# A later projection and norm of the second token tile, another order of the sample's steps, and first gather buffers in another slot

### What is the reference?

```python
h = rms_norm(xp, g_norm_mix)
qa, ka, va, qb, kb, vb, gb, ld, ga, gbr = mixer_inputs(h, pos, w_in, ...)
ya = windowed_attention(...); yb = gated_linear_attention(...)      # and new states
m = sigmoid(ga) * (ya @ w_branch_a) + sigmoid(gbr) * (yb @ w_branch_b)
x = x + m @ w_out                                                   # output projection
h = rms_norm(x, g_norm_ffn)
q = (h @ w_q).reshape(rows, 8, 2, 64)
s = einsum('thcd,hcnd->thcn', q, sub_keys)                          # scores, 128 keys a half
sv, si = top_k(s, 16)
cand = sv[:, :, 0, :, None] + sv[:, :, 1, None, :]                  # 256 sums
fv, fpos = top_k(cand, 16); eidx = expert numbers of fpos           # 16 experts of 16384
wts = softmax(fv)
act = gelu(einsum('thkd,td->thk', u[eidx], h))
x = x + einsum('thk,thkd->td', wts * act, v[eidx])
y = rms_norm(x, g_norm_final)
```

### What does the change do?

Buffers: the first gathers go to two buffers laid in ring slot 0 (free once `pqC` has read it) instead of two in the slots of the first gate weights; the two buffers that were lent from step 4 to 24 are gone, and so is the wait of the weights `wq1b` on them, which now go to slot 5 after `wB1`. Two buffers (5 and 6) are in the queue from the start and not from gather 29, and buffers 4 and 7 join at 57 and not at 34. The output projection of B moves from steps 21 to 24 to steps 38 to 47, its squares from 55 to 89, and its norm, transposes, high and low rows behind them. In C's chain the key transposes come ahead of `sqC`, the state updates are split around the steps of the chain, all eight second gates come after `psC` (five of them ahead of `list0`, three behind), and the copy of the scores waits for the first state's store alone.

```diff
-    jobs += [("cza", "v"), ("czb", "v"), ("o0", "v"), ("mTq", "a"), ("o1", "v"), ("woC", "v"), ("us0.0", "v"),
-             ("us0.1", "v"), ("sqC", "a"), ("ybT0", "v"), ("ybT1", "v"), ("hTC", "v"), (f"gr{SECOND_GATES[0]}", "a"),
-             ("us1.0", "v"), ("us1.1", "v"), ("kk0", "v"), ("kk1", "v"), ("pqC", "a"), ("pqTC", "a"), ("psC", "a")]
-    jobs += [(f"gr{m}", "a") for m in SECOND_GATES[1:6]] + [("list0", "x")]
-    jobs += [(f"gr{m}", "a") for m in SECOND_GATES[6:8]]
+    jobs += [("cza", "v"), ("czb", "v"), ("o0", "v"), ("mTq", "a"), ("o1", "v"), ("woC", "v"), ("kk0", "v"), ("kk1", "v"),
+             ("sqC", "a"), ("us0.0", "v"), ("us0.1", "v"), ("hTC", "h"), ("ybT0", "v"), ("ybT1", "v"), ("pqC", "a"),
+             ("us1.0", "v"), ("pqTC", "a"), ("us1.1", "v"), ("psC", "a")]
+    jobs += [(f"gr{m}", "a") for m in SECOND_GATES[0:5]] + [("list0", "x")]
+    jobs += [(f"gr{m}", "a") for m in SECOND_GATES[5:8]]
...
-         ("wo1", 5, "o2"), ("wq0", 6, "o1"), ("wq1", 0, "woC"), ("wo0b", 3, "za7"), ("wq1b", 0, "lent")]
+         ("wo1", 5, "o2"), ("wq0", 6, "o1"), ("wq1", 0, "woC"), ("wo0b", 3, "za7"), ("wq1b", 5, "wB1")]
...
-NB = 12
-OPENS = {0: (0, 1, 2, 3), 4: (10, 11), 16: (8, 9), 29: (5, 6), 34: (4, 7)}
-CLOSES = {24: (10, 11)}
+NB = 10
+OPENS = {0: (5, 6, 0, 1), 4: (2, 3), 16: (8, 9), LAST_OPENED: (4, 7)}
...
-NORM_AT, HIGH_AT, LOW_AT = (27, 58), (28, 66), (30, 74)
+SECOND_AT = 89
+NORM_AT, HIGH_AT, LOW_AT = (27, SECOND_AT + 2), (28, SECOND_AT + 6), (30, SECOND_AT + 10)
+QUARTERS_AT = (80, SECOND_AT + 13)
...
-SECOND_PIECES = ((21, 21), (22, 22), (23, 23), (24, 24))
-for _i, (_b, _drain) in enumerate(zip((6, 5, 3, 7), (28, 29, 29, 31))):
+SECOND_PIECES = ((38, 39), (40, 41), (43, 44), (46, 47))
+for _i, (_b, _drain) in enumerate(zip((4, 5, 4, 5), (41, 43, 46, 49))):
...
-        (uv5, uv6), _ = place(t_at[2], ("uv5", [P, 2 * D]), ("uv6", [P, 2 * D]))
+        (uv5, uv6), _ = place(ring_at, ("uv5", [P, 2 * D]), ("uv6", [P, 2 * D]))
...
                 if q == 0:
 
+                    pool.wait_ge(filled, AT["pqC"] + 1)
+                if q == 2:
+
                     pool.wait_ge(filled, AT["gr3"] + 1)
-                if q == 2:
+                if q == 4:
 
                     pool.wait_ge(filled, AT["gr7"] + 1)
...
-            act.wait_ge(mixer_out, 16 * N_MIX_OUT)
+            act.wait_ge(first_state_out, 16)
             copy(sc[:, 0].rearrange("r h n -> r (h n)"), drains("psC"), "psC")
```

More of the change, by code:

```diff
@@ L140 @@
 AT = {name: i for i, (name, _) in enumerate(JOBS)}
-DRAINS = {k: [n for n, e in JOBS if e == k] for k in "vax"}
-ORDINAL = {n: i + 1 for e in "vax" for i, n in enumerate(DRAINS[e])}
+DRAINS = {k: [n for n, e in JOBS if e == k] for k in "vaxh"}
+ORDINAL = {n: i + 1 for e in "vaxh" for i, n in enumerate(DRAINS[e])}
 DRAINER = dict(JOBS)
@@ L153 @@
 GROUPS = 32
+LAST_OPENED = 57
 N_UNITS = 9
@@ L166, in buffer_order @@
     for q in range(NQ):
-        queue = list(OPENS.get(q, ())) + [s for s in queue if s not in CLOSES.get(q, ())]
+        queue = list(OPENS.get(q, ())) + queue
         order.append(queue[0])
@@ L178, in slot_of @@
     return ORDER_OF_BUFFERS[q]
-LENT = max(q for q in range(NQ) if slot_of(q) > 9)
 USES = [sum(slot_of(p) == slot_of(q) for p in range(q + 1)) for q in range(NQ)]
@@ L250 @@
          ("pq1", "a", 19, 20, 3), ("ps1", "a", 20, 20, 7), ("la1", "v", 24, 24, 2), ("lb1", "v", 37, 37, 5)]
-SECOND_PIECES = ((21, 21), (22, 22), (23, 23), (24, 24))
-for _i, (_b, _drain) in enumerate(zip((6, 5, 3, 7), (28, 29, 29, 31))):
+SECOND_PIECES = ((38, 39), (40, 41), (43, 44), (46, 47))
+for _i, (_b, _drain) in enumerate(zip((4, 5, 4, 5), (41, 43, 46, 49))):
     WORK += [(f"wB{_i}", "b", SECOND_PIECES[_i][1], _drain, _b)]
-WORK += [("hB0", "a", 59, 59, 5), ("hB1", "a", 60, 60, 4), ("pq2", "a", 33, 34, 5), ("ps2", "a", 35, 36, 5),
+WORK += [("hB0", "a", SECOND_AT + 3, SECOND_AT + 3, 5), ("hB1", "a", SECOND_AT + 4, SECOND_AT + 4, 4), ("pq2", "a", 33, 34, 5), ("ps2", "a", 35, 36, 5),
          ("fq0", "a", 36, 37, 4)]
@@ L392, in hybrid_step @@
         hl = (hla, hlb)
-        (uv10, uv11), _ = place(ring_at, ("uv10", [P, 2 * D]), ("uv11", [P, 2 * D]))
-        uv = (uv0, uv1, uv2, uv3, uv4, uv5, uv6, uv7, uv8, uv9, uv10, uv11)
+        uv = (uv0, uv1, uv2, uv3, uv4, uv5, uv6, uv7, uv8, uv9)
         xq = (h2[:, 0, :].rearrange("p (q e) -> p q e", q=4), h2[:, 1, :].rearrange("p (q e) -> p q e", q=4),
@@ L416, in hybrid_step @@
                                                                                 "e8_landed", "gffn_landed"))
-        mixer_out = sem("mixer_out")
+        mixer_out, first_state_out = sem("mixer_out"), sem("first_state_out")
         cache_copied = sem("cache_copied")
@@ L422, in hybrid_step @@
         filled = sem("bank_filled")
-        drained = {"v": sem("bank_drained_v"), "a": sem("bank_drained_a"), "x": sem("list_drained")}
+        drained = {"v": sem("bank_drained_v"), "a": sem("bank_drained_a"), "x": sem("list_drained"),
+                   "h": sem("sample_rows_drained")}
         v_step = sem("v_step")
@@ L456, in hybrid_step @@
         half_scored = sem("half_scored")
-        N_SMALL_IN, N_CACHE_IN, N_MIX_OUT = 2, 4, 8
+        N_SMALL_IN, N_CACHE_IN, N_MIX_OUT = 2, 4, 7
         def take(eng, job):
@@ L527, in _ @@
             for unit, i, last in UNITS:
-                if last == "lent":
+                if unit == "wq1b":
                     sp.wait_ge(mixer_out, 16 * N_MIX_OUT)
                     sp.dma_start(gffn[:, :], g_ffn[0:1, :].broadcast_to([P, D])).then_inc(gffn_landed, 16)
-                    sp.wait_ge(combined, LENT + 1)
-                elif last in WORK_AT:
+                if last in WORK_AT:
                     sp.wait_ge(work_filled, WORK_AT[last] + 1)
@@ L567, in _ @@
                                      st[:, 4, p, :]).then_inc(mixer_out, 16)
-                    need(sp, "us1.1")
-                    for p in range(2):
+                    for p, out in enumerate((first_state_out, mixer_out)):
+                        need(sp, f"us{p}.1")
                         sp.dma_start(ns_sample[0, :, 2 * p:2 * p + 2].rearrange("b h d e -> (h d) b e"),
-                                     s0[:, p]).then_inc(mixer_out, 16)
+                                     s0[:, p]).then_inc(out, 16)
                     sp.wait_ge(filled, AT["kk1"] + 1)
@@ L582, in _ @@
             sp.wait_ge(mixer_out, 16 * N_MIX_OUT)
+            sp.wait_ge(first_state_out, 16)
             for i in range(len(FINALS)):
@@ L640, in gather @@
                 if q == 0:
+                    pool.wait_ge(filled, AT["pqC"] + 1)
+                if q == 2:
                     pool.wait_ge(filled, AT["gr3"] + 1)
-                if q == 2:
+                if q == 4:
                     pool.wait_ge(filled, AT["gr7"] + 1)
-                if q == 4:
-                    pool.wait_ge(filled, AT["pqC"] + 1)
                 if q == 16:
@@ L654, in gather @@
                     pool.wait_ge(merged, KT)
-                if q == 29:
-                    pool.wait_ge(work_filled, WORK_AT["wB1"] + 1)
-                if q == 34:
+                if q == LAST_OPENED:
                     pool.wait_ge(work_filled, WORK_AT["wB3"] + 1)
@@ L938, in _, with sample_update @@
             branch_quarters("wb", "czb", ybT)
-            def sample_update(p):
+            def sample_update(p, i):
                 pe.wait_ge(decayed, 1)
                 pe.wait_ge(vblk_ready, 2 * p + 2)
[L944 to L950, removed]
+                bank = open_(f"us{p}.{i}")
+                for hh in range(2):
+                    lanes, rows = slice(BK * hh, BK * hh + BK), slice(64 * hh, 64 * hh + SAMP)
+                    ins = pe.matmul(bank[lanes, :], ke[rows, C, p, lanes], vblks[hh][:, 4 * i:4 * i + 4, :],
+                                    start=True, stop=True)
+                close(ins)
             def read_states(t):
@@ L982, in _ @@
             quarters_of("wo", "woC", mTc)
[L983 to L995, removed]
             pe.wait_ge(keys_landed, 16)
@@ L1001, in _ @@
                 close(ins)
+            bank = open_("sqC")
+            pe.wait_ge(c_ssq, 1)
+            close(pe.matmul(bank[:, 0:1], C_("quad"), cstat[:, 0:1], start=True, stop=True))
+            sample_update(0, 0)
+            sample_update(0, 1)
+            bank = open_("hTC")
+            pe.wait_ge(c_normed, 1)
+            for m in range(2):
+                ins = pe.transpose(bank[:, m * P:m * P + P], h2q[:, m * P:m * P + P], ident)
+            close(ins)
+            turn_read(A)
+            turn_read(B)
             need(pe, "hTC")
             quarters_of("wq", "pqC", htc)
+            sample_update(1, 0)
             bank = open_("pqTC")
@@ L1008, in _ @@
             close(ins)
+            sample_update(1, 1)
             bank = open_("psC")
@@ L1023, in _ @@
             close(ins)
-            for mt in SECOND_GATES[1:6]:
+            for mt in SECOND_GATES[0:5]:
```

(38 more changed lines are left out.)

### What does the profiler show before the change?

How to read it: one execution, slowest core, us unless ns; L and a number is a source line. 1 busy time by engine, 2 the same in 40 slices (tenths; PEclk the granted TensorE clock), 3 DMA queues, 4 the chain that set the end, 5 groups by cost and what they waited for, 6 DMA issues and landing times.

```text
span 965.9 us, 13809 instructions
## 1 busy us (share of the span) xinstructions
PE 730.7 (76%) x4618; PEld 382.3 (40%) x4618; DVE 591.1 (61%) x1472; ACT 383.9 (40%) x1175; POOL 299.2 (31%) x317
## 2 busy tenths in 40 slices
PE   6999989989998777756866666865766765766664
PEld 4777767577676423312312212311411411211121
DVE  2122453574647987597677667777766766755454
ACT  2140533232245544457534334345434334333344
POOL 3100010203333533253343433333333433343330
PEclk9999999999999776795775956755855855555555
DMA  9932229718999999999999999999999999999994
GB/s 333 303 114 88 88 88 287 254 55 321 422 425 422 426 425 426 359 419 426 427 426 427 426 426 427 425 426 424 426 426 426 426 427 426 426 427 427 426 426 184
DMA packets 67675, 347.44 MB, mean 360 GB/s; under 512 B 8931, under 2 KB 14150, under 8 KB 30726
## 3 DMA queue, kind: packets, MB, share of 16 engines
q0 software_dynamic: 42352, 306.16, 75.8%
q1 hardware_dynamic: 25120, 40.34, 12.4%
q10 hardware_dynamic: 134, 0.08, 0.0%
HBM read 344.03 MB, written 3.54 MB: 360 GB/s over the span
## 4 chain that ended last, share of the span: by engine, by line
DMA 39%; PE 37%; DVE 9%; issue 8%; ACT 6%; POOL 0%; ACTq 0%; DVEq 0%; POOLq 0%
DMA uv<-in_peer_uv,idx 39%; PE ps L705 10%; PE ps L1132 6%; PE ps L815 3%; PE ps L1145 3%; PE ps L1055 3%; DVE uv L2036 2%; PE ps L1109 2%; PE ps L697 1%; ACT acts L1452 1%; PE ps L796 1%; ACT wz L1455 1%; ACT L1444 1%; PE ps L1082 1%; ACT acts L1444 1%
## 5 line engine op out<-in xcount | busy, mean ns | idle before, releaser
L2036 DVE CUSTOM_DVE_ANT_0 uv<-ps,uv 128x1024 f32<-128x1024 f32 x288 | 350.0, 1222 | 186.8 <-DMA uv<-in_peer_uv,idx 149.5
L666 POOL DMA_INDIRECT uv<-in_peer_uv,idx x288 | 276.6, 960 | 461.3 <-PE ps L1132 390.7
L1132 PE MATMUL ps<-uv,wz 128*32 128x256 f32 x2304 | 260.7, 539 | 201.6 <-ACT wz L1455 201.3
L1444 ACT ACTIVATE acts<-dots 128x1 f32<-128x1 f32 x288 | 58.1, 202 | 364.3 <-DVE dots L2036 363.9
L1132 PEld LDWEIGHTS ps<-uv,wz 128*32 128x32 f32 x2304 | 53.6, 128 | 376.6 <-ACT wz L1455 352.4
L705 PE MATMUL ps<-hT,ring 128*128 128x256 f32 (+2 forms) x512 | 123.0, 399 | 0.0
L705 PEld LDWEIGHTS ps<-hT,ring 128*128 128x128 f32 x512 | 96.1, 190 | 22.6 <-issue 1.0
L1455 ACT ACTIVATE wz<-cst,acts 128x32 f32<-128x32 f32 x288 | 92.5, 321 | 9.4
L1452 ACT ACTIVATE acts<-acts,wT 128x1 f32<-128x1 f32 x288 | 84.8, 295 | 9.3
L1109 PE MATMUL ps<-hla,e 128*128 128x512 f32 x160 | 77.6, 576 | 9.8 <-DVE dots L2036 8.7
L1109 PE MATMUL ps<-hlb,e 128*128 128x512 f32 x128 | 70.8, 649 | 0.0
(11 more groups left out here) (338 smaller groups left out, 720.6 us busy)
## 6 DMA issues: line engine op xcount, KB each, us to landing
ring<-in_w_in SPq DMA_DIRECT2D x8, 2048.0 KB, 9.0
uv<-in_peer_uv,idx POOLq DMA_INDIRECT x288, 19.9
tslot<-in_w_out SPq DMA_DIRECT2D x2, 2048.0 KB, 20.0
ring<-in_w_peer_q SPq DMA_DIRECT2D x2, 2048.0 KB, 18.4
tslot<-in_w_branch_a SPq DMA_DIRECT2D x2, 1024.0 KB, 10.5
tslot<-in_w_branch_b SPq DMA_DIRECT2D x1, 2048.0 KB, 17.3
ring<-in_w_out SPq DMA_DIRECT2D x1, 2048.0 KB, 8.8
tslot<-in_w_peer_q SPq DMA_DIRECT2D x1, 2048.0 KB, 8.5
```

The source lines that it names most:

```text
L666: pool.indirect_dma_start(uv[s][:, :], None, peer_uv, bass.IndirectOffsetOnAxis(ap=idx[:, u, at:at + 1], axis=0)).then_inc(uv_landed[s], 16)
L1132: ins = pe.matmul(ps[32 * c:32 * c + 32, bank, c0:c0 + 256], wz[q % NS], uv[s][:, D + 256 * c:D + 256 * c + 256], start=opens, stop=True, ...
L1444: act.activation(acts[:, 0, s:s + 1], dots[:, s:s + 1], ACT.Gelu).then_inc(gelu_done, 1)
L2036: dve.tensor_tensor_reduce(u, rows, u, 1.0, 0.0, ALU.mult, ALU.add, dots[:, s:s + 1]).then_inc(dotted, 1)
```

### What were the times without the change?

| | before |
|---|---|
| median of 3 runs | 967.69 us (967.33 to 968.83) |
| span of the profiled execution | 965.9 us |
| PE busy | 730.7 us (76%) |
| DVE busy | 591.1 us (61%) |
| ACT busy | 383.9 us (40%) |
| moved by DMA | 347.44 MB, of it 306.16 MB by the gathers' queue |
| first gather issued | 219.1 us |
| share of the chain that ended last | DMA 39%, PE 37%, DVE 9%, issue 8%, ACT 6% |

### What happened to the run time?

The edit cost 0.68% of the run time.

The changed kernel takes 974.8 us (median of five runs, 974.03 to 976.3); the kernel before took 967.69 us beside it. The ratio is 1.0068, 95% interval 1.0051 to 1.0085: the change costs 0.7%, about 7 us.

What follows compares the result with a forecast made beforehand. From the first gathers on, the DMA engines at 425 GB/s were taken to set the time. Start gain 1, middle gain 2.5, projection cost 0.3: 967.7 - 1 - 2.5 + 0.3 = 964.5 us, 8 times in 10 between 960.5 and 969.0.

Steps and rivals of the forecast that it cites:

- The queries can't start before the second half of their weights has landed: Start, sample's chain: weights land at 190.8 us, queries began at 191.5, so at most 0.7 us won; 0.5 counted.
- The moved gate of 3.6 us: Start: a gate moves behind the scores, PE reaches its first combine about 3 us later, buffers return later; costs 1 us.
- Four gathers that can go at once: Start, behind the queries: four gathers instead of two fill the DMA hole at 225 to 230 us, worth 1.4 us.
- The hole at 395 to 410 us: Middle: second tile's squares, table loads and norm stall unit 3's weights; moved to step 89, 2.5 of 3.8 us won.
- The later projection with fewer buffers: Middle: second projection falls into steps where DVE is busiest, with eight buffers instead of ten; net cost 0.3 us.
- the weights' load that now falls there: Middle: the 2 MB query weights load, falling at the later projection, gives engines time to catch up; within the 0.3 us cost.
- The strongest way to a slower kernel: Gathers run dry at stream start and steps 45 to 60, some 6 us; about 971 us; slower by over 0.2%: 0.17.

### Why was the prediction wrong?

The prediction was 964.5 us, faster; measured were 974.8 us. The main cause of the measured outcome is the place of one gate. The change took it out of the wait for the sample's query weights and put it behind the scores; with the gate alone put back the kernel took 969.1 us, ratio 1.0008 instead of 1.0068, so its place cost 5.8 us (3.9 to 7.7). The prediction had counted 1 us for it, and nothing for TensorE's clock. The second cause is the place of the 2 MB load of the last query weights, and the third miss is that the hole closed in the middle brought no clear gain.

- *The queries can't start before the second half of their weights has landed, so at most 0.7 us is won there; counted 0.5.* Right: they began 10.5 us after the sample's output projection instead of 11.0.
- *The moved gate of 3.6 us brings PE to its first combine about 3 us later, at a cost of 1 us.* This is the step that failed, in two ways. First, the size: the first combine came 7.4 us later (56.5 us after the output projection, 49.1 before). The prediction moved the gate but did not ask what PE does in the wait that it leaves empty. PE sat idle for 5.9 us, the granted clock fell to a mean of 0.70 at 192 to 198 us, and the queries took 5.03 us instead of 3.63. After a second wait, of 2.0 us for the list, it was 0.79 at 220 to 225 us, and three gates took 12.1 us instead of 10.5. With the gate computed in the wait for nothing, and again later, the granted clock at 192 to 198 us was 1.00 and the kernel took 972.4 us, ratio 1.0037: the clock's part is 3.0 us, the gate's own place 2.8 us, each uncertain by about 2 us. The remaining 0.7 us of the 7.4 are in the order of the sample's other steps, also in the kernel with the gate put back (49.8 against 49.1); its two state updates of 1.0 us, which stood in the shadow of the load, now stand in the chain. Second, the price of 1 us: the fifth and sixth gather, whose buffers lie where gate weights lay, went only behind the last gate, 11.8 us after the first gather (6.6 us with the gate put back), and the seventh only behind the first combine. The DMA stream ran dry at 235 to 240 and 250 to 255 us (287 and 292 GB/s).
- The Trainium skill says in "TensorE: Matmul & The Clock Gate", section "HAM oscillation — how this bites in real kernels", that PE waiting for a DMA between bursts of matmuls falls back to the low clock, so that the next burst starts cold. The trace agrees: PE idle for 5.9 us in the wait for the load, then two overlapped query matmuls in 0.64 us instead of 0.41.
- *Four gathers that can go at once fill the hole at 225 to 230 us, worth 1.4 us.* The four gathers did go at once, but the hole moved behind them, to 235 to 240 us, as the fifth had to wait for the last gate.
- *The hole at 395 to 410 us comes from the second tile's squares, table loads and norm, and 2.5 of its 3.8 us are won.* The mechanism was right and the size was off. The prediction took 1.3 us off because other work also causes the hole, but the hole closed entirely; what failed is that a closed hole was counted as time. With these steps moved in the kernel before, and nothing else, DMA moved 419 and 428 GB/s from 390 to 410 us, and the time was 967.6 us, ratio 0.9996 (0.9985 to 1.0007): 0.4 us, within the noise, where 2.5 was counted. Bytes were 4.2 us ahead at 420 us and 3.6 us at 930 us, the last gather only 1.2 us.
- The Trainium skill says in "DMA: Bandwidth & Descriptors", section "Why a DMA increments its semaphore by 16 and not by 1", that a DMA runs on up to 16 engines that finish independently, and that only the full count says that all has landed. By that rule, bytes that the less loaded engines move ahead of the others bring no gather home sooner. The thinner stream at the end fits it, 324 and 283 GB/s at 944 to 948 us where the kernel before had 433 and 413, but no run here shows the load of the single engines, so this stays an argument.
- *The later projection with fewer buffers costs 0.3 us, and the weights' load that now falls there gives the engines time to catch up.* Wrong in sign for the load. The place where a load is wanted is where the gathers can't go, and that is at step 32, whose gather waits for tile A's first list (5.1 us in the changed kernel). Before, this 2 MB load filled that wait. Without it DMA fell to 321 and 347 GB/s at 310 to 330 us. With the projection early again and the load behind it the kernel took 973.0 us, ratio 1.0047; with the load alone held back from there, 979.1 us, ratio 1.0114. So the load's place is worth 6.5 us, the later projection by itself wins about 4.5 (each uncertain by about 3 us), and the change's net loss here is 2.0 us; with the gate put back the same step was worth 2.1 us (0.5 to 3.8).
- *The strongest way to a slower kernel was gathers running dry at the start and around steps 45 to 60, about 971 us.* The start was named rightly, but fewer buffers did not make that hole either: with the same buffers and the gate put back DMA moved 419 to 428 GB/s from 230 to 260 us. The second hole was at the gathers of steps 32 to 38, at 310 to 330 us, and with the same buffers and the early load it shrank from 4.4 us to 1.7 us.

With gate and projection both back in the changed kernel it took 966.8 us, ratio 0.9986 (0.9972 to 1.0000). So these two, the gate's place and the load's, account for the loss; what is left of the change is at or just below the time before.

### What carries over to other kernels?

Before work is moved out of a wait, look at what stays in the wait: work off the chain that fills it also holds the granted clock for what follows, and here useless matmuls in it were worth about 3 us. When a large load is moved, ask which stretch it filled: here 2 MB were worth 6.5 us more where the gathers were held by a list than later in the full stream. A hole in GB/s is not yet time: closing one of 4.2 us brought no clear gain here, so test it alone, by time, before it is counted.

### What did the runs show that was not expected?

- Most of a hole closed in the middle was gone at the end: 4.2 us of bytes ahead at 420 us were 1.2 us at the last gather and 0.4 us, within the noise, in the ratio.
- A wait of 2.0 us of PE for the list was followed by a granted clock of 0.79 at 220 to 225 us in the changed kernel, and of 1.00 in the kernel with the early projection, whose wait was 1.97 us; three gates took 12.1 us in the one and 10.5 us in the other. Nearly the same wait may or may not cost the clock. In the latter the queries had taken 6.1 us and not 5.0, so in all the low clock cost about 3.0 us in the one and 2.5 us in the other.
- Sixteen matmuls, 3.6 us in all, that nobody reads made the changed kernel 3.0 us faster (1.0 to 5.1).
